# SSD stage of a hybrid decoder step: two elementwise products moved from GpSimd (SBUF operands) to VectorE (PSUM operands)

## What was changed

GpSimd no longer makes `xde` and `csc`. VectorE makes `xde` right behind `xd`, from the same PSUM bank, with a weight `dt_end` = dt times `to_end` computed once ahead of the loop. ScalarE writes `exp(cs)` back to the PSUM bank that it read, behind the four Relu operations that read it, and VectorE multiplies the bank with C into `csc`, in a new `head_c` (once ahead of the chain of states, once between the two `head_g`). Cores, data, and TensorE's products stay as they are.

```diff
+            ... ("dt_end", [P, CH, SSD_HEADS], F32), ...
...
                 last.then_inc(seg_ready.sem, 1)
-                nc.scalar.activation(csc[:, e, :], ps[:, (6, 4)[e], :], ACT.Exp).then_inc(ecs_ready.sem, 1)
                 act.wait_ge(seg_ready.sem, seg_ready.now(0, h))
+                nc.scalar.activation(ps[:, (6, 4)[e], :], ps[:, (6, 4)[e], :], ACT.Exp).then_inc(ecs_ready.sem, 1)
                 nc.scalar.activation(gbuf[:, e, :], gbuf[:, e, :], ACT.Exp, scale=-1.0).then_inc(decay_ready.sem, 1)
...
             dve.wait_ge(cb_ready, GROUPS)
+            dve.wait_ge(prep_a, 6)
+            link(nc.vector.tensor_tensor(dt_end[:, :, :], dt_tok[:, :, :], to_end[:, :, :], ALU.mult))
...
                                         dt_tok[:, :, 2 * t:2 * t + 2].unsqueeze(3).broadcast_to([P, CH, 2, HD]),
+                                        ALU.mult)
+                dve.wait_ge(states_ready.sem, states_ready.now(0, t - 1))
+                nc.vector.tensor_tensor(xde[:, :, :].rearrange("p c (h d) -> p c h d", h=2),
+                                        ps[:, 4, :].rearrange("p (c h d) -> p c h d", c=CH, h=2),
+                                        dt_end[:, :, 2 * t:2 * t + 2].unsqueeze(3).broadcast_to([P, CH, 2, HD]),
                                         ALU.mult).then_inc(xd_ready.sem, 1)
...
+            def head_c(t, e):
+                dve.wait_ge(ecs_ready.sem, ecs_ready.now(0, 2 * t + e))
+                nc.vector.tensor_tensor(csc[:, e, :], ps[:, (6, 4)[e], :], ct[:, t // GT, :], ALU.mult
+                                        ).then_inc(csc_ready.sem, 1)
...
+                head_c(t, 0)
                 tile_states(t)
                 head_g(t, 0)
+                head_c(t, 1)
                 head_g(t, 1)
...
             for t in range(SSD_T):
-                pool.wait_ge(xd_ready.sem, xd_ready.now(0, t))
-                pool.wait_ge(states_ready.sem, states_ready.now(0, t - 1))
-                nc.gpsimd.tensor_tensor(xde[:, :, :].rearrange("p c (h d) -> p c h d", h=2),
-                                        xd[:, t % 2, :, :].rearrange("p c (h d) -> p c h d", h=2),
-                                        to_end[:, :, 2 * t:2 * t + 2].unsqueeze(3).broadcast_to([P, CH, 2, HD]),
-                                        ALU.mult).then_inc(xde_ready.sem, 1)
-                for e in range(2):
-                    pool.wait_ge(ecs_ready.sem, ecs_ready.now(0, 2 * t + e))
-                    nc.gpsimd.tensor_tensor(csc[:, e, :], csc[:, e, :], ct[:, t // GT, :], ALU.mult
-                                            ).then_inc(csc_ready.sem, 1)
                 if t % 2:
                     add_outer(t - 1)
...
                 spread(t, 1)
-                pe.wait_ge(xde_ready.sem, xde_ready.now(0, t))
                 pe.wait_ge(hin_ready.sem, hin_ready.now(0, t - 1))
```

More of the change, by code:

```diff
@@ L224, in build @@
             ("sel_1", [SSD_HEADS, P], F32R))
-        (sctail, b_tok, cb, xd, xde, hin, gbuf, csc, state, stmp, outer, bb, cbb, ydec, scx, sel_0, end_ssd) = plan(
+        (sctail, b_tok, cb, xd, xde, hin, dt_end, gbuf, csc, state, stmp, outer, bb, cbb, ydec, scx, sel_0, end_ssd) = plan(
             end_branch, ("sctail", [P, SC_T, 2 + NS], F32), ("b_tok", [P, GROUPS, CH, P], F32), ("cb", [P, GROUPS, NP], F32),
             ("xd", [P, 2, CH, P], F32), ("xde", [P, CH, P], F32),
-            ("hin", [P, CH + 1, P], F32), ("gbuf", [P, 2, NP], F32), ("csc", [P, 2, NP], F32),
+            ("hin", [P, CH + 1, P], F32), ("dt_end", [P, CH, SSD_HEADS], F32), ("gbuf", [P, 2, NP], F32), ("csc", [P, 2, NP], F32),
             ("state", [P, 2, NS, P], F32), ("stmp", [P, NS, P], F32), ("outer", [P, NS, P], F32), ("bb", [P, NS, P], F32),
@@ L351, in build @@
         xd_ready = signal("xd_ready", 2)
-        xde_ready = signal("xde_ready", 2)
         states_ready = signal("states_ready", 2)
```

## The computation

```python
def ssd_chunked(xh, dt, a, bm, cm):
    ...
    xd = (xh * dt[..., None]).reshape(...)
    cs = jnp.cumsum(la, axis=2)
    ...
    y_diag = jnp.einsum("bclsg,bclsge,bcsgep->bclgep", cb, decay, xd)
    to_end = jnp.exp(cs[:, :, -1:] - cs)
    chunk_states = jnp.einsum("bclgn,bclge,bclgep->bcgepn", bc, to_end, xd)
    ...
    y_off = jnp.einsum("bclgn,bcgepn,bclge->bclgep", cc, h_in, jnp.exp(cs))
    y = (y_diag + y_off).reshape(b, t, SSD_HEADS, SSD_HEAD_DIM)
```

## Where the time went without the edit

| | us |
|---|---|
| median of 3 executions | 1539.03 (1538.46 to 1540.69) |
| span of the profiled execution | 1537.4 |
| TensorE busy | 1486.9 (97%) |
| VectorE busy | 829.3 (54%) |
| ScalarE busy | 496.8 (32%) |
| GpSimd busy | 208.4 (14%) |

### One profiled run, no edit

One profiled execution on the slowest core, in us unless ns is written; L12 is line 12 of the kernel. 1 busy time (PEld: TensorE's weight loads), 2 busy tenths in 40 slices (PEclk: granted clock), 3 DMA queues, 4 the chain that ended last, 5 costly groups with the idle time before them and its releaser, 6 DMA issues.

```text
span 1537.4 us, 28766 instructions
## 1 busy us (share of the span) xinstructions
PE 1486.9 (97%) x11698; PEld 1425.1 (93%) x11698; DVE 829.3 (54%) x973; ACT 496.8 (32%) x715; POOL 208.4 (14%) x159
## 2 busy tenths in 40 slices
PE   5999999999999999996999998999999999999999
PEld 5999999999999898986976887889999999999999
DVE  6444444333364745676865699967554444443222
ACT  4222222222252433521222555454323222222121
POOL 4000000010000000033500567711020000000000
PEclk9999999999999999997999999999999999999999
DMA  5323323334331321354944835365523323323322
GB/s 154 97 82 95 95 83 92 97 102 121 96 90 55 89 82 55 95 201 142 318 142 130 124 112 157 77 183 172 165 82 97 95 82 95 95 83 89 100 89 79
DMA packets 279480, 172.56 MB, mean 112 GB/s; under 512 B 13344, under 2 KB 261376, under 8 KB 279296
## 3 DMA queue, kind: packets, MB, share of 16 engines
q1 hardware_dynamic: 273120, 156.80, 36.1%
q0 software_dynamic: 2848, 8.60, 1.7%
q10 hardware_dynamic: 3456, 6.39, 1.1%
HBM read 154.04 MB, written 17.73 MB: 112 GB/s over the span
## 4 chain that ended last, share of the span: by engine, by line
PE 86%; DVE 10%; DMA 2%; issue 1%; ACT 1%; SPq 1%; POOL 0%; DVEq 0%; ACTq 0%
PE ps L426 75%; PE ps L1802 3%; PE ps L1703 2%; DVE w_lo L407 2%; DVE gbuf L1260 2%; PE ps L1593 1%; PE ps L1619 1%; DVE bt L1101 1%; PE ps L1603 1%; DVE prod L1295 1%; PE ps L1609 1%; DMA out_ssd_p<-hin 1%; DVE hin L1253 1%; DVE ydec L1271 1%; PE ps L1583 0%
## 5 line engine op out<-in xcount | busy, mean ns | idle before, releaser
L426 PE MATMUL ps<-xg_hi,w_hi 128*128 128x260 f32 x2512 | 519.4, 288 | 37.2 <-DVE w_lo L407 32.0
L426 PE MATMUL ps<-xg_hi,w_lo 128*128 128x260 f32 x2512 | 510.7, 285 | 0.0
L426 PE MATMUL ps<-xg_lo,w_hi 128*128 128x260 f32 x2512 | 510.3, 285 | 0.0
L426 PEld LDWEIGHTS ps<-xg_hi,w_hi 128*128 128x128 f32 x2512 | 392.7, 191 | 49.7 <-issue 24.7
L407 DVE TENSOR_TENSOR w_lo<-stage,w_hi 128x1024 fp32r<-128x1024 f32 (+1 forms) x229 | 296.5, 1295 | 243.0 <-ACT w_hi L402 237.7
L426 PEld LDWEIGHTS ps<-xg_hi,w_lo 128*128 128x128 f32 x2512 | 392.2, 191 | 0.0
L426 PEld LDWEIGHTS ps<-xg_lo,w_hi 128*128 128x128 f32 x2512 | 391.6, 191 | 0.0
L402 ACT ACTIVATE w_hi<-stage 128x1024 fp32r<-128x1024 f32 (+1 forms) x229 | 237.1, 1035 | 316.2 <-PE ps L426 248.0
L426 PE MATMUL ps<-hid_hi,w_hi 128*128 128x260 f32 x704 | 141.9, 283 | 0.0
L426 PE MATMUL ps<-hid_hi,w_lo 128*128 128x260 f32 x704 | 141.5, 282 | 0.0
L426 PE MATMUL ps<-hid_lo,w_hi 128*128 128x260 f32 x704 | 141.3, 282 | 0.0
(11 more groups left out here) (282 smaller groups left out, 1598.5 us busy)
## 6 DMA issues: line engine op xcount, KB each, us to landing
stage<-in_w_in SPq DMA_DIRECT2D x69, 512.0 KB, 4.9
stage<-in_ffn_w_gate SPq DMA_DIRECT2D x44, 512.0 KB, 3.8
stage<-in_ffn_w_up SPq DMA_DIRECT2D x44, 512.0 KB, 3.9
stage<-in_ffn_w_down SPq DMA_DIRECT2D x32, 448.0 KB, 3.5
stage<-in_ffn_w_down SPq DMA_DIRECT2D x16, 512.0 KB, 3.7
pages<-in_cache_sb_k SPq DMA_DIRECT2D x32, 256.0 KB, 4.1
pages<-in_cache_sb_v SPq DMA_DIRECT2D x32, 256.0 KB, 3.2
gates<-gates_kept POOLq DMA_DIRECT2D x24, 260.0 KB, 3.6
```

Of the source, the lines that this page charges most:

```text
L426: mm = nc.tensor.matmul(out[:, h, :], wt[:, r, k, :], v[:, h * HALF:(h + 1) * HALF], start=start and k == 0 and n == 0, stop=stop and k == ...
```

## A guess before measuring

VectorE was taken to bound the loop except in the first pair of tiles, with TensorE close behind. The terms +12.4 - 11 - 4 gave about -2.5 us, so 1536.5 us, between 1527 and 1547.

## Timing with the edit

Run time stayed within half a per cent, down by 0.3%.

The kernel takes 1534.87 us (1532.01 to 1538.62, 12 executions) against 1539.34 us before (1537.53 to 1542.29, 12 executions): a ratio of 0.997, 95% interval 0.996 to 0.998, so 4.5 us or 0.3% faster.

What follows compares the result with a forecast made beforehand.

Steps and rivals of the forecast that it cites:

- -15 us for GpSimd's work and the clock: In the loop: -11 us of collisions with GpSimd's moved work, plus about -4 us from earlier remaining work and less clock dip.
- +12.4 us: In the last three pairs of tiles, VectorE's three more operations per tile were to add 12.4 us, 4.1 us a pair.
- VectorE sets the pace, TensorE is close behind.: In the loop VectorE is the bound except in the first pair; TensorE follows at 31.43 us in an undipped pair.
- The limit of about 10 us: With TensorE close behind VectorE where the change acts, at most about 10 us could be gained in all.
- The first pair of tiles has room for the added work.: In the first pair VectorE is busy only 25.87 of 35.00 us, so its 4.1 us of new work fits.
- -11 us of collisions with the moved work: In the last three pairs, 29% of VectorE's estimated 38 us excess was to go with the moved GpSimd work.
- -4 us from the rest starting earlier and from the clock: GpSimd's remaining work starts some 4 us earlier per tile, under PSUM operations, and the clock dip may shrink: together perhaps -4 us.
- the 38 that the forecast estimated: VectorE's excess in the last three pairs: 106.3 us busy less some 68 at undisturbed durations, about 38 us.
- 29%: Estimated share of the moved work in GpSimd's busy time in the last three pairs: 24 of 83.8 us.
- counter-argument: Removing `csc` frees only half of 11 us, remaining work collides elsewhere: +12.4 - 5.5, about 1546 us; slower overall had 0.35.
- The clock dip.: In the last pair of tiles the clock dip (0.92 of 40.5 us, 3 us) may shrink, as part of the -4 us.

## Looking back

### Why the prediction was right, and where its terms were off

The prediction was 1536.5 us, in a range of 1527 to 1547, with faster the likeliest outcome. Measured were 1534.87 us, a ratio of 0.997 (0.996 to 0.998). The direction and the cause held; the size of its main cost term did not, and that the sum came so near is in part luck. The forecast added -15 us for GpSimd's work and the clock to +12.4 us for VectorE's new work. Measured on the whole kernel, GpSimd's products were worth 10.0 us and VectorE's cost 5.4 us: both terms were too large, and most of the error cancelled. "The loop" is here the stretch of the eight tiles, from the first `xd` to the last `xb` of a profiled execution.

**The main cause.** GpSimd's operations on SBUF held up VectorE's operations with two SBUF operands, and the change took 33 us of such GpSimd work away. Over its VectorE records, the loop's time beyond each form's shortest record fell from 46.8 to 29.6 us, 17.2 us less, against 16.3 us of new VectorE work, much of which went where VectorE had stood still. Three measurements show the cause. With the whole change in place and three unused GpSimd products put back into each tile, the kernel took 1539.86 us, 0.18% more than before the change (ratio 1.0018, 1.0008 to 1.0028), though no hand-over between engines came back. With neither engine making the products, a part of the computation left out, it took 1527.98 us, 0.65% less. And VectorE's `gbuf` products (the decays times `cb`, both in SBUF) fell from 34.9 to 16.5 us busy. Against this stands VectorE's new work, which gives back roughly half: 0.9935 without it, 0.997 with it.

**"VectorE sets the pace, TensorE is close behind."** Held for the change: the loop went from 144.5 to 138.8 us. The limit of about 10 us that the forecast drew from it was too low for the loop: without either engine's products it took 131.1 us, 13.4 less, with TensorE busy 128.6 us of that at a granted clock of 1.00. Before, the clock had been 0.96.

**"The first pair of tiles has room for the added work."** Missed by a little: that pair took 35.5 us instead of 34.3. GpSimd's `stmp` and `outer` now ran beside the convolution's taps, and two of these took 5.03 us instead of 1.54:

```profile
885.59 1.54 DVE L1295 SCALAR_TENSOR_TENSOR prod<-scx,sc_w,prod 128x512 f32<-128x512 f32 x2
```

```profile
883.94 5.03 DVE L1306 SCALAR_TENSOR_TENSOR prod<-scx,sc_w,prod 128x512 f32<-128x512 f32 x2
```

**"+12.4 us of VectorE work in the other three pairs."** This is the mis-sized term. With GpSimd's products gone, VectorE's own cost the loop 7.7 us over all four pairs and the kernel 5.4 us; with GpSimd's load kept they cost the loop 0.4 us and the kernel 2.8 us. Both are well under 12.4; that the cost is smaller still beside a busy GpSimd rests on single loops and isn't shown by the kernels' times. The forecast added busy times as if VectorE were working all the time that it was busy. In the trace before, most of a 2.2 us `gbuf` product was standing still (0.68 us is its bare time), and a product from PSUM runs in that gap: 0.68 us in the middle of a GpSimd operation of 2.34 us, with the next `gbuf` product ending 0.55 us behind it.

**"-11 us of collisions with the moved work, -4 us from the rest starting earlier and from the clock."** The sum was near for the loop, where GpSimd's products cost 13.4 us, and too large for the kernel, where they cost 10.0 us. The split was wrong. In the last three pairs VectorE's excess over its shortest records was 39.9 us, close to the 38 that the forecast estimated, but only 4.9 us of it lay under the moved products, not 29%. This is what the forecast's counter-argument said, that their removal frees only half of the 11 us. The rest of the gain came from the work behind them in GpSimd's program, which no longer began together with `gbuf`. The counter-argument's conclusion (1546 us) fell with that: moving the weighting of C alone gave 1530.94 us, 0.9954 of before (0.9941 to 0.9967). A part did land elsewhere, as it warned: the convolution's taps went from 10.8 to 16.4 us busy and `zs` from 7.3 to 9.0, each standing behind GpSimd operations that now ran later in the pair.

**The clock dip.** It didn't simply shrink. Inside the last pair the granted clock rose from 0.91 to 0.95, and over the whole loop from 0.96 to 0.98. Right behind it the clock was higher too, 0.92 against 0.83 over the same 104 matmul records. TensorE then waited 3.1 us for VectorE instead of 1.2, and its next 27 matmul records took 5.60 us at a granted clock of 0.70 in the mean (so partly at 1.2 GHz) instead of 4.00 us at 1.00 (2.4 GHz). Of 5.6 us won in the loop 2.1 us were lost there.

**What the forecast didn't ask: are the two halves of the change equally good?** They aren't. Moving only the weighting of the states' input cost 0.34% (1541.75 us, ratio 1.0034, 1.0021 to 1.0047); moving only the weighting of C gained 0.46%, against 0.3% for both together. The intervals of the last two just touch (0.9941 to 0.9967 and 0.996 to 0.998), but the loops agree with them: 136.3 us and 138.8 us. GpSimd's `xde` took 1.05 us and ran beside VectorE's `xb`, an operation with a PSUM operand, so it cost little where it was (the `zs` product behind `xb` was stretched by some 0.3 us in a tile). With it on VectorE and `csc` left on GpSimd the loop took 148.2 us instead of 144.5. That the whole change is beaten by its half is likely, not shown by a direct comparison.

**Where the operand lies was decisive.** With the same split of work, but the exponential in SBUF, so that VectorE's product had two SBUF operands, the kernel took 1538.25 us, a ratio of 0.9999 (0.9987 to 1.0012): the whole gain gone. The sixteen products took 679 to 2911 ns each there, and 676 to 690 from PSUM. The Trainium skill states this in "SBUF — State Buffer", section "Who interferes with whom": the port pair that VectorE and GpSimd share is an exclusive lock; a VectorE instruction with two SBUF inputs contends with a GpSimd instruction that reads SBUF, and one with at most one SBUF input (outside the modes that use both ports) doesn't. The trace agrees: a `w_lo` that started 1.83 us ahead of the end of GpSimd's `outer` took 2.91 us, 1.70 more than the shortest `w_lo` of its shape (1.21 us), so it stood still in nearly all of the overlap; the products from PSUM never stretched (673 to 693 ns even where unused GpSimd products had been put back beside them); and the reductions of `stmp`, which the Trainium skill also calls free of contention, took 1204 to 1214 ns with GpSimd busy or idle.

### What to carry to other kernels

Where VectorE and GpSimd work on SBUF in the same stage, compare each VectorE group's minimum with its median, one shape at a time: here the difference was waiting for GpSimd. Taking GpSimd work away then pays through whatever of VectorE stands behind GpSimd's queue, not only through what runs beside the moved operation. Work given to VectorE in exchange was cheap with one operand from PSUM (16.3 us busy cost the kernel 3 to 5 us) and took the whole gain with both in SBUF. Busy time is no measure of what it costs while VectorE stands still inside other operations. Move one product at a time: here one of the two moves carried the gain and the other cost something.

### What the runs showed of the hardware that was not expected

Even very small VectorE operations stood behind GpSimd: `zs` of 128x8 elements, with both operands in SBUF, took 166 ns at the minimum and the median and 1171 ns at the worst. The convolution's operations, with two SBUF tensors and a scalar column, stretched as the plain products did: two that have 0.75 us each took 3.51 us together beside a `stmp` of 2.53 us; the first took 2.72 us and ended 0.56 us behind `stmp`, the second its bare 0.75. In the timeline of the kernel after (start, duration), VectorE first, then GpSimd:

```profile
917.82 3.51 DVE L1306 SCALAR_TENSOR_TENSOR prod<-scx,sc_w,prod 128x512 f32<-128x512 f32 x2
```

```profile
917.45 2.53 POOL L1503 TENSOR_TENSOR stmp<-state,cbb 128x1024 f32<-128x1024 f32 x1 [2.82 <-DVE zs L1285]
```
